# The second token half of the last column pair, cut into 112 and 160 tokens

## The edit

In the last layer, the last pair of w_down is worked in three parts of the tokens: the first half (0 to 271), a middle part of 112 tokens (272 to 383) and a late part of 160 (384 to 543). Each part loads the same weights again. Middle and late have their own PSUM banks, squares, sum over partitions, root, reciprocal and update. The middle part's norm and update are placed on VectorE beside the late part's matmuls; the output rows that lie in the middle part's tokens are turned when its x is done. The output order and PSUM banks of the output rows follow from that. Other layers and pairs keep their two halves. Cut to its core:

```diff
-OUTPUTS = [(0, 0), (0, 1), (1, 0), (1, 1), (2, 0), (3, 0), (NC, 0), (2, 1), (3, 1), (NC, 1)]
+OUTPUTS = [(0, 0), (0, 1), (1, 0), (1, 1), (2, 0), (2, 1), (3, 0), (NC, 0), (3, 1), (NC, 1)]
+MIDDLE, LATE = 2, 3
+SUM_BANK = [0, 3, 1, 0]
+BORDERS = [(0, H2), (H2, T), (H2, 3 * CH), (3 * CH, T)]
...
         def cols(half):
-            return slice(H2 * half, H2 * half + H2)
+            return slice(*BORDERS[half])
...
+                def parts(n):
+                    return (0, MIDDLE, LATE) if l + 1 == DEPTH and DOWN[n][0] == 3 else (0, 1)
                 for n in range(N_DOWN - DOWN_TAIL):
-                    for half in range(2):
+                    for half in parts(n):
                         down_half(n, half)
...
+                else:
+                    for n in tail:
+                        down_half(n, 0)
+                    for n in tail:
+                        if n == tail[2]:
+                            post_sums(l, 1, 0)
+                        down_half(n, MIDDLE)
+                    for n in tail:
+                        down_half(n, LATE, (lambda: post_sums(l, 1, MIDDLE)) if n == tail[2] else (lambda: None))
+                    post_sums(l, 1, LATE)
...
             for n, (c, kq) in enumerate(OUTPUTS):
-                if n in (0, 4, 7):
-                    pe.wait_ge(x_updated.sem, x_updated.at(DEPTH - 1, {0: 12, 4: 14, 7: 16}[n]))
+                if n in (0, 4, 5, 6, 8):
+                    pe.wait_ge(x_updated.sem, x_updated.at(DEPTH - 1, {0: 12, 4: 14, 5: 16, 6: 18, 8: 20}[n]))
...
+                    if ly == DEPTH:
+                        update(l, 0, lambda pair: post_add(norm, 3, MIDDLE) if pair == 0 else None)
+                        recip_post(l, half_count(norm, MIDDLE), y_count(norm, 3, MIDDLE), MIDDLE)
+                        update(l, MIDDLE, lambda pair: post_add(norm, 3, LATE) if pair == 1 else None)
+                        recip_post(l, half_count(norm, LATE), y_count(norm, 3, LATE), LATE)
+                        update(l, LATE)
+                        return
```

More of the change, by code:

```diff
@@ L98, in y_count @@
 def y_count(norm, pair, half):
-    return 8 * norm + Y_ORDER[norm].index((pair, half)) + 1
+    return 8 * norm + Y_ORDER[norm].index((pair, min(half, 1))) + 1 + (half == LATE)
 def add_count(norm, pair, half):
@@ L106, in add_count, with half_count @@
             for o in ((pair_half, (4, pair_half[1])) if pair_half[0] == 3 else (pair_half,))]
-    return 8 * norm + adds.index((pair, half)) + 1
+    return 8 * norm + adds.index((pair, min(half, 1))) + 1 + 2 * (half == LATE)
+def half_count(norm, half):
+    return 2 * norm + min(half, 1) + 1 + (half == LATE)
 TASK = {name: n + 1 for n, name in enumerate(t for ts in TASKS_AFTER.values() for t in ts)}
 OUT_ORDER = [(0, 0), (1, 0), (0, 1), (1, 1), (2, 0), (2, 1), (3, 0), (3, 1)]
-OUTPUTS = [(0, 0), (0, 1), (1, 0), (1, 1), (2, 0), (3, 0), (NC, 0), (2, 1), (3, 1), (NC, 1)]
+OUTPUTS = [(0, 0), (0, 1), (1, 0), (1, 1), (2, 0), (2, 1), (3, 0), (NC, 0), (3, 1), (NC, 1)]
 BY_SCALAR, BY_VECTOR = [0, 1, 2, 3, 4, 5, 6, 8], [7, 9]
+MIDDLE, LATE = 2, 3
+SUM_BANK = [0, 3, 1, 0]
+BORDERS = [(0, H2), (H2, T), (H2, 3 * CH), (3 * CH, T)]
 OUT_LAST = {2: 0, 3: 1}
@@ L343, in build @@
         final_turned, final_out, final_out_vec = sem("final_turned"), sem("final_out"), sem("final_out_vec")
-        mix_free = sem("mix_free")
+        mix_free, middle_done = sem("mix_free"), sem("middle_done")
         tables_landed = signal("tables_landed", 16 * 16)
@@ L402, in cols, with wide, bank_of @@
         def cols(half):
-            return slice(H2 * half, H2 * half + H2)
+            return slice(*BORDERS[half])
+        def wide(half):
+            return BORDERS[half][1] - BORDERS[half][0]
+        def bank_of(group, half):
+            return 4 * group + 2 * half if half < MIDDLE else 4 * group + 2 if half == MIDDLE else 4 * (1 - group) + 2
         def bank_pair(group, half):
-            return ps[:, 4 * group + 2 * half:4 * group + 2 * half + 2, 0:H2]
+            bank = bank_of(group, half)
+            return ps[:, bank:bank + 2, 0:wide(half)]
         def load_part(eng, n):
@@ L421, in output_bank @@
         def output_bank(n):
-            return [0, 1, 4, 5, 2, 3, 6, 7][n % 8]
+            return [4, 5, 6, 7, 1, 2, 3, 0, 4, 5][n]
         def turned_x(n, kq, copy):
@@ L464, in pair_done @@
                 eng.wait_ge(done.sem, done.at(layer, n))
+            elif half == MIDDLE:
+                eng.wait_ge(middle_done, 1)
             else:
@@ L657, in unit_half @@
                     for ct in range(2):
-                        out = ps[:, 4 * group + 2 * half + ct, 0:H2]
+                        out = ps[:, bank_of(group, half) + ct, 0:wide(half)]
                         wh, wl = (w[s][:, i, P * ct:P * ct + P] for w in (w_hi, w_lo))
@@ L662, in unit_half @@
                         mm = pe.matmul(out, wh, lo[:, cols(half)], start=False, stop=ends)
-                if half:
+                if half == MIDDLE:
+                    if last:
+                        mm.then_inc(middle_done, 1)
+                elif half:
                     mm.then_inc(w_used[s], 1)
@@ L691, in sum_squares @@
                 pe.wait_ge(squares.sem, squares.at(layer, n))
-                pe.matmul(ps[:, bank, 0:H2], ones[:], acc[:, 0, cols(half)], start=True, stop=True)\
+                pe.matmul(ps[:, bank, 0:wide(half)], ones[:], acc[:, 0, cols(half)], start=True, stop=True)\
                   .then_inc(sums.sem, 1)
@@ L738, in post_sums @@
             def post_sums(layer, norm, half):
-                sum_squares(layer, post_acc, add_count(norm, 4, half), post_sum, 3 * half, half)
+                sum_squares(layer, post_acc, add_count(norm, 4, half), post_sum, SUM_BANK[half], half)
             def idle_products(n):
@@ L1085, in down_half @@
                     if k0 == 0:
-                        pe.wait_ge(y_made.sem, y_made.at(l, 16 + 2 * (2 * pair + half) + 2))
+                        n_free = 2 * pair + half if half < MIDDLE else 2 * pair + 1 if half == MIDDLE else 2 * pair + 3
+                        pe.wait_ge(y_made.sem, y_made.at(l, 16 + 2 * n_free + 2))
                     if pair == 0 and half == 0:
@@ L1097, in down_half @@
                               wide_done if ends else None, after_two=after_two)
+                def parts(n):
+                    return (0, MIDDLE, LATE) if l + 1 == DEPTH and DOWN[n][0] == 3 else (0, 1)
                 for n in range(N_DOWN - DOWN_TAIL):
-                    for half in range(2):
+                    for half in parts(n):
                         down_half(n, half)
[L1101 to L1106, removed]
+                tail = range(N_DOWN - DOWN_TAIL, N_DOWN)
+                if l + 1 < DEPTH:
+                    for n in tail:
+                        down_half(n, 0)
+                    for n in tail:
+                        down_half(n, 1, (lambda: post_sums(l, 1, 0)) if n == tail[1] else (lambda: None))
+                else:
+                    for n in tail:
+                        down_half(n, 0)
+                    for n in tail:
+                        if n == tail[2]:
+                            post_sums(l, 1, 0)
+                        down_half(n, MIDDLE)
+                    for n in tail:
+                        down_half(n, LATE, (lambda: post_sums(l, 1, MIDDLE)) if n == tail[2] else (lambda: None))
+                    post_sums(l, 1, LATE)
             for n, (c, kq) in enumerate(OUTPUTS):
-                if n in (0, 4, 7):
-                    pe.wait_ge(x_updated.sem, x_updated.at(DEPTH - 1, {0: 12, 4: 14, 7: 16}[n]))
+                if n in (0, 4, 5, 6, 8):
+                    pe.wait_ge(x_updated.sem, x_updated.at(DEPTH - 1, {0: 12, 4: 14, 5: 16, 6: 18, 8: 20}[n]))
+                if n == 5:
+                    pe.wait_ge(y_made.sem, y_made.at(DEPTH - 1, 2 * y_count(1, 3, LATE)) + 8)
                 if n >= 8:
@@ L1193, in post_half @@
                         k = 2 * pair + ct
-                        act.activation(y[:, k, cols(half)], ps[:, 4 * group + 2 * half + ct, 0:H2], ACT.Copy,
+                        act.activation(y[:, k, cols(half)], bank_pair(group, half)[:, ct, :], ACT.Copy,
                                        scale=gain_of(l, gain, k)).then_inc(y_made.sem, 1)
                 def post_root_half(norm, half):
-                    act.wait_ge(post_sum.sem, post_sum.at(l, 2 * norm + half + 1))
-                    act.activation(r_post[:, 0, cols(half)], ps[:, 3 * half, 0:H2], ACT.Sqrt,
+                    act.wait_ge(post_sum.sem, post_sum.at(l, half_count(norm, half)))
+                    act.activation(r_post[:, 0, cols(half)], ps[:, SUM_BANK[half], 0:wide(half)], ACT.Sqrt,
                                    bias=eps[:, 0:1], scale=1.0 / D).then_inc(post_root.sem, 1)
@@ L1331, in last_pairs @@
                     post_root_half(norm, 0)
+                    if l + norm == DEPTH:
+                        for part in (MIDDLE, LATE):
```

(7 more changed lines are left out.)

## What the kernel has to compute

```python
def rmsnorm(x, g):
    return x * lax.rsqrt(jnp.mean(x * x, -1, keepdims=True) + EPS) * g

f = jax.nn.silu(h @ w_gate) * (h @ w_up)
x = x + rmsnorm(f @ w_down, g_post_ffn)      # after layer 2, x is the output
```

## Where the time went without the edit

| | |
|---|---|
| median of 3 runs | 1281.08 us (1278.5 to 1282.04) |
| profiled execution, its own time | 1280.46 us |
| span of the profiled execution | 1278.7 us |
| TensorE matmuls busy | 1264.0 us, 99% of the span |
| VectorE busy | 888.5 us, 69% |
| ScalarE busy | 542.1 us, 42% |
| the chain that ended last, by engine | PE 95%, DVE 2%, issue 1%, DMA 1%, ACT 1% |

### One profiled run, no edit

One profiled execution on the slowest core, in us unless ns is written; L12 is line 12 of the kernel. 1 busy time (PEld: TensorE's weight loads), 2 busy tenths in 40 slices (PEclk: granted clock), 3 DMA queues, 4 the chain that ended last, 5 costly groups with the idle time before them and its releaser, 6 DMA issues.

```text
span 1278.7 us, 24809 instructions
## 1 busy us (share of the span) xinstructions
PE 1264.0 (99%) x10305; PEld 1236.6 (97%) x10305; DVE 888.5 (69%) x1277; ACT 542.1 (42%) x853; POOL 37.4 (3%) x64
## 2 busy tenths in 40 slices
PE   9999999999999999999999999999999999999997
PEld 8999998999999999999999999999999999999996
DVE  6746687598888888422696567967898888881225
ACT  6432225556444445322453412364644444462222
POOL 3000002000000000000030000110000000000000
PEclk9999999999999999999999999999999999999998
DMA  9122225213333333221542222252223333232221
GB/s 305 54 70 83 68 67 164 73 34 100 91 100 100 100 100 100 67 91 58 158 136 83 84 68 61 67 177 67 69 68 96 99 100 100 83 108 65 85 91 70
DMA packets 144566, 120.16 MB, mean 94 GB/s; under 512 B 5624, under 2 KB 141064, under 8 KB 144200
## 3 DMA queue, kind: packets, MB, share of 16 engines
q1 hardware_dynamic: 141408, 108.97, 28.1%
q0 software_dynamic: 2752, 9.05, 2.4%
q10 hardware_dynamic: 296, 0.56, 0.1%
HBM read 113.87 MB, written 4.69 MB: 93 GB/s over the span
## 4 chain that ended last, share of the span: by engine, by line
PE 95%; DVE 2%; issue 1%; DMA 1%; ACT 1%; SPq 0%; POOL 0%; DVEq 0%; ACTq 0%; POOLq 0%
PE ps L660 21%; PE ps L662 21%; PE ps L661 21%; PE ps L1065 9%; PE ps L1066 9%; PE ps L1067 9%; DMA w_raw<-in_w_in 1%; PE ps L827 1%; PE ps L692 1%; PE ps L854 1%; PE ps L870 1%; DVE r_pre L1579 1%; PE ps L914 1%; PE ps L789 1%; PE ps L849 0%
## 5 line engine op out<-in xcount | busy, mean ns | idle before, releaser
L1502 DVE TENSOR_TENSOR w_lo<-w_raw,w_hi 128x1024 fp32r<-128x1024 f32 (+1 forms) x144 | 165.0, 1161 | 175.4 <-ACT w_hi L1134 175.2
L1065 PE MATMUL ps<-t_hi,g_whi 128*128 128x272 f32 x896 | 260.5, 291 | 2.5 <-ACT g_whi L1364 0.8
L1066 PE MATMUL ps<-t_hi,g_wlo 128*128 128x272 f32 x896 | 258.6, 289 | 0.0
L1067 PE MATMUL ps<-t_lo,g_whi 128*128 128x272 f32 x896 | 258.1, 288 | 0.0
L660 PE MATMUL ps<-h_hi,w_hi 128*128 128x272 f32 x832 | 247.2, 297 | 0.6 <-DVE evac L1585 0.4
L662 PE MATMUL ps<-h_lo,w_hi 128*128 128x272 f32 x832 | 239.9, 288 | 0.0
L661 PE MATMUL ps<-h_hi,w_lo 128*128 128x272 f32 x832 | 239.6, 288 | 0.0
L1134 ACT ACTIVATE w_hi<-w_raw 128x1024 fp32r<-128x1024 f32 (+1 forms) x144 | 142.5, 1007 | 157.6 <-DMA w_raw<-in_w_down 120.4
L660 PE MATMUL ps<-f_hi,w_hi 128*128 128x272 f32 x704 | 202.8, 288 | 0.0
L662 PE MATMUL ps<-f_lo,w_hi 128*128 128x272 f32 x704 | 202.5, 288 | 0.0
L661 PE MATMUL ps<-f_hi,w_lo 128*128 128x272 f32 x704 | 202.3, 287 | 0.0
(11 more groups left out here) (209 smaller groups left out, 2064.1 us busy)
## 6 DMA issues: line engine op xcount, KB each, us to landing
w_raw<-in_w_in SPq DMA_DIRECT2D x52, 512.0 KB, 3.9
w_raw<-in_w_down SPq DMA_DIRECT2D x36, 512.0 KB, 3.4
g_blk<-in_w_gate SPq DMA_DIRECT2D x64, 256.0 KB, 3.1
g_blk<-in_w_up SPq DMA_DIRECT2D x64, 256.0 KB, 3.4
w_raw<-in_w_out SPq DMA_DIRECT2D x16, 512.0 KB, 3.4
w_raw<-in_w_gate SPq DMA_DIRECT2D x12, 512.0 KB, 3.9
w_raw<-in_w_up SPq DMA_DIRECT2D x12, 512.0 KB, 3.8
w_raw<-in_w_down SPq DMA_DIRECT2D x16, 256.0 KB, 2.7
```

The costliest lines, as they stand in the source:

```text
L1065: pe.matmul(out, wh, t_hi[i][:, k, :], start=begins and k == 0, stop=False, skip_group_check=True)
L1066: pe.matmul(out, wl, t_hi[i][:, k, :], start=False, stop=False, skip_group_check=True)
L1067: mm = pe.matmul(out, wh, t_lo[i][:, k, :], start=False, stop=(k == 3), skip_group_check=True)
L1502: vec.tensor_tensor(w_lo[s][:, 0:nk, :], w_raw[s][:, 0:nk, :], w_hi[s][:, 0:nk, :], ALU.subtract)\
```

## Forecast, written ahead of the run

TensorE bounds the kernel up to the last matmul, then a serial chain sets the end. From 1281.1 us, 12.3 and 0.4 added and 4.9 removed give 1288.9; predicted 1289 us, range 1278 to 1293.

## Measured

Slower: a run takes 0.63% more time than it did.

The changed kernel takes 1288.13 us (median of 4 runs, 1287.82 to 1289.73) against 1281.56 us for the kernel before beside it. The ratio is 1.0063, with a 95% interval of 1.0051 to 1.0075: the change makes the kernel about 0.6% slower. The profiled execution took 1287.9 us, with a span of 1286.0 us (before 1278.7).

What follows compares the result with a forecast made beforehand.

Steps and rivals of the forecast that it cites:

- The size of the load, read from durations alone: TensorE's split matmuls: loading 128 weight columns takes about 100 ns, 64 columns 50; matmul spacing 100 to 125 ns, likeliest 109.
- What the split adds on TensorE: Last pair's second half on TensorE: 132 matmuls split in two cost 93 ns each, 12.3 us more (9.9 to 16.5).
- one more sum over partitions: On TensorE, the split needs one further sum over partitions, adding 0.4 us.
- What the chain gives back: Serial chain behind the last matmul: handling 160 instead of 272 tokens saves 4.9 us together.
- the reciprocal: In the chain behind the last matmul: falls from 1.86 to 1.1 us with fewer tokens.
- the updates: Eight updates in the chain behind the last matmul: fall from 5.7 to 3.35 us.
- the turning: Transposes in the chain behind the last matmul: 12 become 8, from 2.14 to 1.4 us.
- That the middle part's chain hides: The middle 112 tokens' own chain runs beside the late part's matmuls, hidden behind them.
- The sum: Whole kernel: 1281.1 + 12.3 + 0.4 - 4.9 = 1288.9 us.
- The other side: TensorE loads overlap fully, split costs 1.3 us, kernel about 1278 us; chance 0.07 for faster by over 0.3%.

## Review

### Why the prediction was right, point by point

The main cause of the measured outcome: every one of the 132 matmuls of 272 tokens became two, each of which loads its own 128 weight columns, and such matmuls follow one another at 112 ns whether they have 16 or 240 tokens. Two short matmuls cost 2 x 112 ns, the long one 125 ns. That is 13 us on the engine that sets the end, and the shorter chain behind gives back only 5.0 us. With 64 instead of 128 weight columns in the short matmuls (the other 64 output columns left out) and nothing else altered, the kernel took 1277.94 us instead of 1288.13; with the split matmuls put alone into the kernel before, it took 1293.36 us against 1279.69.

- **The size of the load, read from durations alone.** The trace of before had no fp32r matmul with few tokens. It had loads of 128 columns with 188 ns and of 64 with 138; the prediction read the difference, 50 ns for 64 columns, as the price by column and the rest as a constant that overlaps, and so took about 100 ns for a load and, by judgement between that and 125, 109 ns for a spacing. Measured, in blocks of equal fp32r matmuls set behind the kernel's last store: 112 ns for 128 columns and 58 for 64 (16 tokens, full clock). The 138 ns were those of a plain float32 load; that an fp32r load of 64 columns has the same record, 136 ns, was seen only afterwards. The Trainium skill's page "TensorE: Matmul & The Clock Gate", section "LDWEIGHTS (loading the stationary operand)", gives columns divided by 1.2 in ns, so by estimate 107 and 53; the traces agree within a tenth. The Trainium skill has another figure on the same page, "TensorE: Matmul & The Clock Gate", in the section "Back-to-back issue gap": about 81 ns a matmul at 128 tokens in a stream of loads and matmuls. By that, as an estimate, the split would have cost some 5 us and the change ended even; the traces do not agree, and no fp32r stream here came near it with 128 weight columns: 112 ns from 16 to 240 tokens.
- **What the split adds on TensorE.** Predicted 12.3 us and 0.4 us for one more sum over partitions. Measured 3.53 us in the three weight units ahead of the tail and 9.57 us in the five of the tail, 13.1 us together; the extra sum is about 0.24 us of the latter by the chain of waits, so each split matmul costs (13.1 - 0.24) / 132 = 97 ns, where the prediction had 93.
- **What the chain gives back.** Predicted 4.9 us, measured 4.99 (16.39 to 11.40 us from the last square to the end). The closeness is in part luck, for the terms are off both ways: the reciprocal gave 0.70 us for a predicted 0.76, the updates 1.9 for 2.35, because a VectorE instruction here does not shrink quite with its tokens (0.49 us for 320 elements, 0.72 for 544), and the turning 1.03 for 0.74. The turning gained from something that the prediction did not reckon with: TensorE's granted clock was 0.70 on the mean (first 0.50, then 1.00, that is 1.2 and then 2.4 GHz) in the 12 transposes of the kernel before, and 1.00 in the 8 of the changed one. As an estimate, 12 at the latter's pace would take 1.11 x 12 / 8 = 1.67 us, so fewer tokens gave about 0.56 us and the clock about 0.47. The sum over partitions, 1.07 us before at 0.62 and 0.55 at 1.00, had some of that too; how much is not shown.
- **That the middle part's chain hides.** It does. Its reciprocal ran from 1269.65 us on, and two of its four updates were through over 2 us before the late part's last matmul. The other two ran behind the late part's first adds and ended at 1276.95 us, 0.03 us before the late reciprocal began, so nothing was left to spare. The late chain was not held up: its first add began 0.03 us after ScalarE's square ended, and its reciprocal 0.03 us after ScalarE's root.
- **The sum.** Predicted 1289 us, measured 1288.13; as a rise, 7.8 us predicted and 6.6 by the medians. The stages of the two profiled executions sum to +7.3 us in span. The stages that the change touches give +8.1 us; the 0.8 us to the good lie ahead of the change and are not its doing.
- **The other side.** Had the loads hidden, the prediction saw about 1278 us. The kernel with half the weight columns, in which they nearly do, took 1277.94 us, 1.8 us less than the 1279.69 of the kernel before beside it. There 112 and 160 tokens took 58 + 74 = 132 ns, against 125 for the long matmul. The 58 is still the pace of the load, for 16 tokens take as long with 64 columns; with 32 columns 112 tokens take 52 ns, so at the pace of their tokens alone the two would take about 126 ns and the split would cost next to nothing.

### What to carry to other kernels

In the fp32r streams measured here a matmul with weights of its own costs the longer of its weight load and its moving columns, so cutting the moving side below the load's time (here between 240 and 272 tokens for 128 weight columns) buys nothing and pays the load again. Not every stream keeps to that 112 ns: in the kernel before, 16 plain float32 matmuls of 128 tokens, each with a load of 128 weight columns from one half of the partitions or the other, took 1.16 us at the full clock, some 59 ns each. Why was not tried. Before a tail is cut finer, set the gain behind the last matmul against the number of matmuls split: here 5.0 us stood against 97 ns each, even at 51 of them, and 132 were split. Here a load's time could be read ahead from two groups of loads with different column counts, though no row showed it bare. Which two groups are read matters: the loads of the transposes in the same trace show 141 ns for 128 columns and 97 for 32, which read the same way would have given 59 ns.

### What the runs showed of the hardware that was not expected

The granted clock fell in pure blocks of short matmuls, but not in the changed kernel. One run set blocks of equal fp32r matmuls behind the changed kernel's last store. In it the clock fell from 1.00 to 0.50 (1.2 GHz) inside the block of 16 tokens with 128 weight columns, which stood behind matmuls of 272 tokens, stayed there through 64, 112 and 160 tokens, and came back inside the block of 208. It fell once more with 64 weight columns, where the block of 16 tokens gave way to that of 112, and was back when the block of 160 began. The windows view of that run (stretch, us, busy and records, granted clock, DMA share, GB/s):

```profile
1300.00:1301.00 1.00, 1.00 (x11) 1.00 0.00 0
1304.00:1305.50 1.50, 1.50 (x9) 0.50 0.00 0
...
1319.00:1323.00 4.00, 4.00 (x21) 0.50 0.00 0
1329.00:1333.00 4.00, 4.00 (x21) 0.50 0.00 0
1341.00:1342.50 1.50, 1.50 (x16) 1.00 0.00 0
...
1367.00:1368.00 1.00, 1.00 (x13) 0.50 0.00 0
```

At 0.50 the spacing of 112 and of 160 tokens was 213 ns each, by the timeline's rows there (21 matmuls in 4.68 us with a last one of 0.415), nearly twice the 112 ns:

```profile
1318.61 4.68 PE L1165 MATMUL ps<-f_hi,w_hi 128*128 128x112 f32 x21
...
1328.68 4.68 PE L1165 MATMUL ps<-f_hi,w_hi 128*128 128x160 f32 x21
```

The changed kernel ran 264 matmuls of 112 and 160 tokens, behind 272 tokens, at 1.00 all the way. Had its clock fallen too, the loss would, as an estimate, have been larger by 264 x (213 - 112) ns, 27 us. Which difference between the two streams kept the clock up was not tried.
